# A retention and convolution mixer: gate projection and head norm by channels, adaLN folds in pairs, and two adaLN units moved from VectorE to TensorE

## What was changed

The gate projection g now comes after v, is computed with channels on partitions, in four blocks, and its blocks stand between other work. The mean over the head is taken out of v on VectorE (`center_v`) before v is used, so the retention output has no mean left; that output is computed with channels on partitions too, by 16 matmuls with v as the weights in place of 24 with the weighted scores as the weights. The variance comes from a matmul with the matrix of group means. The eight transposes before the output projection go away, and silu and norm are applied on VectorE in `gate_y`. Units 6 and 7, and 8 and 9, of `ada_w` are folded in pairs. Units 10 and 11 are multiplied on TensorE between pieces of the output projection, where VectorE summed them before, and are folded there; the vector goes straight into `gate_ffn`. In the first stage the transposes of x and the folds come one step earlier. Some declarations are left out of the diff.

```diff
-    used = ("q", "k", "h", "c", "b", "g", "v")
+    used = ("q", "k", "h", "c", "b", "v", "g")
...
-    BY_DVE = range(4, 12)
+    BY_DVE = range(4, 10)
...
-            return part_done, u + 1
+            return part_done, u + 1 if u < 4 else u - 5
...
             sp.wait_ge(weighted_ready, H)
-            sp.wait_ge(g_ready, 1)
             load_first_gate(1)
...
-            pool.wait_ge(fold_read, 12)
-            nc.gpsimd.tensor_tensor(gate_ffn[:, :], gate_fold[:, :], gate_ffn[:, :], ALU.add).then_inc(gate_ready, 1)
...
-                if u >= 2:
+                if u == 11:
+                    pe.wait_ge(part_read, u)
+                elif u >= 2:
                     pe.wait_ge(part_read, u - 1)
...
+            def fold_pair(u):
+                pe.wait_ge(part_read, u + 2)
+                pe.wait_ge(fold_read, u)
+                both = part[:, :, :].rearrange("p a c -> p (a c)")
+                for j in range(KD):
+                    last = mm(ps_fold[:, j:j + 1], both[:, j::KD], ones[:, 0:1], start=True, stop=True)
+                last.then_inc(fold_done, 2)
...
+            def channel_block(name, dst, m):
+                w = unit(("win", column_sets.index(name)))
+                for j in range(KD):
+                    last = mm(dst[:, m * S:(m + 1) * S], w[:, j, m * P:(m + 1) * P], hT[:, j, :],
+                              start=(j == 0), stop=(j == KD - 1))
+                return last
...
-            def apply_v(h):
-                w = weighted[h]
-                y0 = ps_q[:, h * DH:(h + 1) * DH]
-                y1 = ps_q[:, RW + h * DH:RW + (h + 1) * DH]
-                mm(y0, w[:, 0:P], v_sb[:, 0, h * DH:(h + 1) * DH], start=True, stop=True)
-                mm(y1, w[:, P:S], v_sb[:, 0, h * DH:(h + 1) * DH], start=True, stop=False)
-                mm(y1, w[:, S:S + P], v_sb[:, 1, h * DH:(h + 1) * DH], start=False, stop=True).then_inc(pv_done, 1)
-
-            def conv_means():
-
-                pe.wait_ge(convsq_ready, 1)
-                pe.wait_ge(weighted_ready, H)
+            def apply_v(m):
+                for h in (2 * m, 2 * m + 1):
+                    lo = 64 * (h % 2)
+                    mm(ps_q[lo:lo + 64, m * S:(m + 1) * S], v_sb[:, 0, h * DH:(h + 1) * DH], weighted[h][:, 0:S],
+                       start=True, stop=False)
+                for h in (2 * m, 2 * m + 1):
+                    lo = 64 * (h % 2)
+                    last = mm(ps_q[lo:lo + 64, m * S + P:(m + 1) * S], v_sb[:, 1, h * DH:(h + 1) * DH],
+                              weighted[h][:, S:S + P], start=False, stop=True)
+                return last
+
+            def group_means(src, done):
                 for i in range(2):
                     last = mm(ps_s[:, i * 512:(i + 1) * 512], conv_groups[:, :],
-                              b_sb[:, 2 * i:2 * i + 2, :].rearrange("p m s -> p (m s)"), start=True, stop=True)
-                last.then_inc(convms_done, 1)
-
-            ada(0)
-            for u in range(1, 4):
+                              src[:, 2 * i:2 * i + 2, :].rearrange("p m s -> p (m s)"), start=True, stop=True)
+                last.then_inc(done, 1)
+
+            for u in range(4):
                 ada(u, partials(u))
-                fold_unit(u - 1)
-                if u >= 2:
-                    last = turn_x(u - 2, TT, banks(2, 4))
-            last.then_inc(xT_done, 1)
-            fold_unit(3)
+                if u < TT:
+                    last = turn_x(u, TT, banks(2, 4))
+                    if u == TT - 1:
+                        last.then_inc(xT_done, 1)
+                fold_unit(u)
...
             pe.wait_ge(k_ready, 2 * TT)
             win_channels("c", ps_q)
-            fold_unit(6)
             pe.wait_ge(qT_ready, 1)
             turn(k_rot, kT_done)
             pe.wait_ge(h_read, 1)
             win_channels("b", ps_p)
-            fold_unit(7)
+            fold_pair(6)
             pe.wait_ge(kT_ready, 1)
             scores(0)
             scores(1)
             pe.wait_ge(u_ready, 1)
-            win_tokens("g", ps_q, between=lambda: (scores(2), scores(3)))
+            win_tokens("v", ps_q, between=lambda: (scores(2), scores(3)))
             scores(4)
             scores(5)
-            fold_unit(8)
+            pe.wait_ge(b_ready, 1)
+            channel_block("g", ps_p, 0)
             scores(6)
             scores(7)
-            pe.wait_ge(b_ready, 1)
-            win_tokens("v", ps_p, between=conv_means)
-            fold_unit(9)
-            pe.wait_ge(g_read, 1)
+            channel_block("g", ps_p, 1).then_inc(g_first, 1)
+            pe.wait_ge(convsq_ready, 1)
+            pe.wait_ge(weighted_ready, H)
+            group_means(b_sb, convms_done)
             pe.wait_ge(v_ready, 2)
-            for h in range(H):
-                apply_v(h)
+            for m in range(CT4):
+                last = apply_v(m)
+            last.then_inc(pv_done, 1)
+            channel_block("g", ps_p, 2)
+            pe.wait_ge(ysq_ready, 1)
+            pe.wait_ge(convroot_ready, 1)
+            group_means(y_root, gnvar_done)
+            channel_block("g", ps_p, 3).then_inc(win_done, 1)
+            fold_pair(8)
 
             wo = [unit(("wout", 0)), unit(("wout", 1))]
             pe.wait_ge(yT_conv, 1)
...
                         last = project(n, t, k)
                     last.then_inc(wout_done, 1)
 
+            pe.wait_ge(gnroot_ready, 1)
             project_conv(0, 0)
+            ada(10)
             project_conv(0, 1)
-            pe.wait_ge(centered, 1)
+            ada(11)
+            pe.wait_ge(y_copied, 1)
             project_conv(1, 0)
-            pe.wait_ge(yret_ready, 1)
-            pe.wait_ge(fold_read, 10)
-            for m in range(CT4):
-                for t in range(TT):
-                    last = nc.tensor.transpose(ps_yT[:, m * S + t * P:m * S + (t + 1) * P],
-                                               q_rot[:, t, m * P:(m + 1) * P], ident[:, :])
-            last.then_inc(yretT_done, 1)
+            fold_unit(10)
             project_conv(1, 1)
-            pe.wait_ge(yT_ret, CT4)
+            fold_unit(11)
+            pe.wait_ge(yret_ready, 2)
...
-            fold_unit(10, ps_s[:, 0:U])
...
-            pe.wait_ge(shift_read, 1)
-            fold_unit(11, ps_s[:, U:2 * U])
...
-            act.wait_ge(win_done, win_turn["g"])
-            nc.scalar.activation(g_silu, tokens(ps_q), ACT.Exp, scale=-1.0).then_inc(g_exp, 1)
-            nc.scalar.copy(g_raw, tokens(ps_q)).then_inc(g_read, 1)
-            act.wait_ge(v_first, 1)
-            nc.scalar.copy(v_sb[:, 0], ps_p[:, 0:RW]).then_inc(v_ready, 1)
+            act.wait_ge(g_first, 1)
+            nc.scalar.activation(g_work[:, 0:2, :], channels(ps_p)[:, 0:2, :], ACT.Exp, scale=-1.0).then_inc(g_exp, 1)
             act.wait_ge(convms_done, 1)
             nc.scalar.activation(b_sb, channels(ps_s), ACT.Sqrt, bias=eps_col[:, 0:1]).then_inc(convroot_ready, 1)
-            act.wait_ge(win_done, win_turn["v"])
-            nc.scalar.copy(v_sb[:, 1], ps_p[:, RW:2 * RW]).then_inc(v_ready, 1)
-            act.wait_ge(centered, 1)
-            nc.scalar.activation(k_rot, q_rot, ACT.Square).then_inc(centered_sq, 1)
-            act.wait_ge(gnvar_ready, 1)
-            nc.scalar.activation(groups[:, 2, :], groups[:, 1, :], ACT.Sqrt, bias=eps_col[:, 1:2],
-                                 scale=1.0 / DH).then_inc(gnroot_ready, 1)
-            act.wait_ge(yretT_done, 1)
-            for m in range(CT4):
-                nc.scalar.activation(yT(m), ps_yT[:, m * S:(m + 1) * S], ACT.Copy,
-                                     scale=small_cols[:, m:m + 1]).then_inc(yT_ret, 1)
+            act.wait_ge(pv_done, 1)
+            nc.scalar.copy(y_ret, channels(ps_q)).then_inc(y_copied, 1)
+            act.wait_ge(y_copied, 1)
+            nc.scalar.activation(y_root, y_ret, ACT.Square).then_inc(ysq_ready, 1)
+            act.wait_ge(gnvar_done, 1)
+            nc.scalar.activation(y_root, channels(ps_s), ACT.Sqrt, bias=eps_col[:, 1:2]).then_inc(gnroot_ready, 1)
+            act.wait_ge(win_done, win_turn["g"])
+            nc.scalar.activation(g_work[:, 2:4, :], channels(ps_p)[:, 2:4, :], ACT.Exp, scale=-1.0).then_inc(g_exp, 1)
+            part_copy(10)
+            part_copy(11)
...
-            act.wait_ge(fold_done, 11)
-            nc.scalar.copy(gate_fold[:, 0:U], ps_s[:, 0:U]).then_inc(fold_read, 1)
...
-            act.wait_ge(fold_done, 12)
-            nc.scalar.copy(gate_fold[:, U:D], ps_s[:, U:2 * U]).then_inc(fold_read, 1)
...
+            def fold_pair_out(u):
+                dve.wait_ge(fold_done, u + 2)
+                tt(modcol[:, {6: 2, 8: 3}[u], :], ps_fold[:, 0:KD], mod_bias[:, u // 2, :], ALU.add).then_inc(fold_read, 2)
...
-            fold_read_out(6)
             dve.wait_ge(u_ready, 1)
             for m in range(CT4):
                 conv(m)
             ada_sums(7)
-            fold_read_out(7)
+            fold_pair_out(6)
             weigh(0)
```

(96 more changed lines are left out.)

## What the kernel has to compute

```python
mod = jax.nn.silu(c) @ ada_w[l] + ada_b[l]                  # (1, 6*1024)
shift_m, scale_m, gate_m, shift_f, scale_f, gate_f = jnp.split(mod[:, None, :], 6, axis=-1)
h = rms_norm(x, norm_mix_g[l]) * (1.0 + scale_m) + shift_m
proj = h @ w_in                                             # 7 blocks of 512 columns
q, k, v, g, b_gate, c_gate, h_conv = jnp.split(proj, ...)
scores = jnp.einsum('bhncd,bhnmd->bhncm', qc, kc) * d_intra[None, :, None]
y_ret = retention(q, k, v, positions)                       # 8 heads of 64
y_ret = (y_ret - mean(y_ret)) * rsqrt(var(y_ret) + 1e-5)    # per token and head
y_ret = silu(g) * y_ret * beta_ret
y_conv = rms_norm(b_gate * conv(c_gate * h_conv)) * beta_conv   # per group of 64
x = x + gate_m * (jnp.concatenate([y_ret, y_conv], -1) @ w_out)
h = rms_norm(x, norm_ffn_g[l]) * (1.0 + scale_f) + shift_f
x = x + gate_f * hier_moe(h, ...)     # router, then gate, up and down of 32 experts
out = rms_norm(x, norm_final_g)
```

## Where the time went without the edit

| | before |
|---|---|
| median of 3 executions | 673.21 us (671.49 to 675.83) |
| the profiled execution, time and span | 671.8 us, 670.0 us |
| TensorE busy | 491.7 us (73%) |
| VectorE busy | 199.8 us (30%) |
| ScalarE busy | 63.1 us (9%) |
| bytes moved by DMA, mean rate | 247.93 MB, 370 GB/s |
| chain that ended last | DMA 47%, PE 44% |
| VectorE reciprocal of 128x512, mean | 3352 ns (x8) |
| VectorE unit sum (L1080 to L1083), one step | 752 ns (x48) |

### Its profile

The page is one execution under the profiler, slowest core; times in us unless marked ns, Lnnn a source line. Parts: engine busy times, 40 slices in busy tenths (PEclk is TensorE's granted clock), DMA queues, the critical chain, the costliest instruction groups (busy, mean ns, idle before and its releaser), DMA issues.

```text
span 670.0 us, 6559 instructions
## 1 busy us (share of the span) xinstructions
PE 491.7 (73%) x2683; PEld 232.2 (35%) x2683; DVE 199.8 (30%) x335; ACT 63.1 (9%) x131; POOL 12.9 (2%) x56
## 2 busy tenths in 40 slices
PE   2899999999997984585675548657744965783574
PEld 0454788558454541141132114113211411241121
DVE  1055647784856422021110202021120202112002
ACT  3131010120122110010000001000000100011002
POOL 3020000000001000000000000000000000000000
PEclk9779999997899897798679789767978877697888
DMA  9999994886479499999999999999999999999994
GB/s 312 387 300 386 326 350 152 310 317 247 157 309 397 170 422 422 422 422 422 422 420 420 421 422 421 422 423 418 423 422 422 421 422 422 420 423 422 421 406 163
DMA packets 53840, 247.93 MB, mean 370 GB/s; under 512 B 5667, under 2 KB 5691, under 8 KB 29758
## 3 DMA queue, kind: packets, MB, share of 16 engines
q1 hardware_dynamic: 53822, 247.68, 92.4%
HBM read 246.63 MB, written 1.05 MB: 370 GB/s over the span
## 4 chain that ended last, share of the span: by engine, by line
DMA 47%; PE 44%; SPq 4%; DVE 3%; issue 1%; ACT 1%; DVEq 0%; ACTq 0%
DMA ring<-in_expert_w_up 19%; DMA late_gate<-in_expert_w_down 14%; DMA arena<-in_expert_w_gate 10%; PE ps L558 9%; PE ps L757 7%; PE ps L571 6%; PE ps L784 5%; PE ps L658 4%; PE ps L744 3%; DMA ring<-in_ada_w 3%; PE ps L548 2%; DMA arena<-in_expert_w_down 2%; PE ps L750 2%; SPq L443 1%; PE ps L533 1%
## 5 line engine op out<-in xcount | busy, mean ns | idle before, releaser
L757 PE MATMUL ps<-ring,arena 128*32 128x512 f32 x768 | 157.6, 791 | 108.1 <-issue 66.5
L757 PEld LDWEIGHTS ps<-ring,arena 128*32 128x32 f32 x768 | 41.5, 140 | 221.7 <-issue 221.6
L784 PE MATMUL ps<-late_gate,arena 128*32 128x512 f32 x480 | 68.2, 719 | 39.8 <-DMA late_gate<-in_expert_w_down 31.7
L757 PE MATMUL ps<-arena 128*32 128x512 f32 x256 | 72.6, 722 | 0.0
L558 PE MATMUL ps<-ring,late_gate 128*128 128x512 f32 x128 | 58.3, 612 | 1.7 <-ACT late_gate L924 1.7
L784 PEld LDWEIGHTS ps<-late_gate,arena 128*32 128x32 f32 x480 | 18.8, 128 | 83.9 <-issue 82.3
L1378 DVE TENSOR_SCALAR arena<-arena 128x512 f32<-128x512 f32 x8 | 3.4, 427 | 139.0 <-ACT arena L1005 139.0
L571 PE MATMUL ps<-late_gate,ring 128*128 128x256 f32 x192 | 41.9, 379 | 0.0
L1391 DVE TENSOR_TENSOR arena<-ps,gate_ffn 128x1024 f32<-128x1024 f32 x7 | 8.6, 1225 | 107.2 <-PE ps L784 107.2
L571 PEld LDWEIGHTS ps<-late_gate,ring 128*128 128x128 f32 x192 | 36.3, 190 | 5.3 <-issue 0.5
L1082 DVE SCALAR_TENSOR_TENSOR part<-ring,cvec,part 128x512 f32<-128x512 f32 x48 | 36.1, 752 | 1.7
(11 more groups left out here) (226 smaller groups left out, 345.6 us busy)
## 6 DMA issues: line engine op xcount, KB each, us to landing
ring<-in_expert_w_up SPq DMA_DIRECT2D x32, 2048.0 KB, 32.5
late_gate<-in_expert_w_down SPq DMA_DIRECT2D x30, 2048.0 KB, 14.6
ring<-in_expert_w_gate SPq DMA_DIRECT2D x16, 2048.0 KB, 17.9
arena<-in_expert_w_gate SPq DMA_DIRECT2D x16, 2048.0 KB, 22.3
ring<-in_ada_w SPq DMA_DIRECT2D x12, 2048.0 KB, 11.9
ring<-in_w_in SPq DMA_DIRECT2D x7, 2048.0 KB, 11.4
ring<-in_w_out SPq DMA_DIRECT2D x2, 2048.0 KB, 9.8
ring<-in_expert_w_down SPq DMA_DIRECT2D x4, 512.0 KB, 15.7
```

What stands on the lines that cost most here:

```text
L757: last = mm(dst[SLOTS * k:SLOTS * (k + 1), :], xgT[:, j, SLOTS * k:SLOTS * (k + 1)], w[2 * h + k // 2][:, k % 2, jj, :], start=(j == 0), s ...
L784: last = mm(ps_xy[SLOTS * k:SLOTS * (k + 1), n * 512:(n + 1) * 512], hidT[:, j, SLOTS * k:SLOTS * (k + 1)], w(k), start=(j == 0), stop=(j ...
```

## On the chip

Change in run time: +0.61%.

| | before | changed |
|---|---|---|
| median | 672.38 us (20 executions) | 676.78 us (20 executions, 671.26 to 681.16) |
| ratio, 95% interval | | 1.0061 [1.0037, 1.0084] |
| the profiled execution, time and span | 671.8 us, 670.0 us | 672.64 us, 670.9 us |

The changed kernel is slower by 0.6%, where 666.7 us were forecast. The profiled execution is one of its fastest. A second profile, of an execution of 676.48 us near the median, is therefore read beside it in the first experiment.

A forecast was written before the change was run, and what follows sets the result against it. TensorE bounds the kernel up to the first expert matmul, then expert loads at full rate, so the end moves with TensorE's gain. Savings on folds, applying v, projection and transposes, less added work, give about -6: 666.7 us, range 662.0 to 671.5.

The forecast's parts named there:

- the sum: TensorE's gains and added work before the first expert matmul at 223.03 us, together about -6 us.
- the reordered first stage: Start of the kernel: earlier folds wait for copies about as long as they save, 0 to -1 us.
- the two limits: TensorE almost without a gap up to the first expert matmul, then expert loads at full rate to the end.
- the mixer's sum: TensorE's savings on folds, applying v, output projection and transposes, against added means, units 10 and 11 and their folds.
- Paired folds: In the mixer: four single folds at 2.01 us become two paired ones, -4.0 us.
- took the low clock away: Output projection: its first 12 matmuls, stretched to 12.22 us where 16 later took 13.75, would gain 1.9 us.
- Applying v: In the mixer: 10.2 us at a granted clock of 0.69 becomes 5.2 us, less if heads overlap; -5.3 us.
- The units on TensorE: Units 10 and 11, between output-projection pieces: 1.7 us each, +3.5 us.
- the folds and means: Means of squares +1.7 us; folds of units 10 and 11 +1.7 us, of which 0.9 comes off behind the residual.
- The new gating chain on VectorE: About 11 us, with two reciprocals of 3.35, hidden behind 19 us of projection and units.
- The named danger: Low clock over gate blocks, units and output projection, or these wait for group norm: about 677 us; slower had chance 0.08.

The follow-up runs named there:

- the first experiment: The changed kernel run once more with no edit, for a second profile: 677.66 us median, ratio 1.0085 to the kernel before.

## Review

### Why the prediction was wrong

**The main cause lay outside the sum: GpSimd starts late, and the new first stage cannot absorb it.** The forecast was 5.7 us less than before; 4.4 us more were measured. Its sum took the start of the kernel as unchanged and priced the reordered first stage at 0 to -1 us; that step failed. The kernel before ended GpSimd's work with a plain add; the change drops it, so that the last GpSimd instructions are three broadcasts. The next execution's first `affine_select` then comes behind 8.9 us in which GpSimd issues nothing (10.68 us instead of 2.01 us), the constants are late, and TensorE's first unit starts at 19.1 us instead of 13.0. With one spare GpSimd add of 128x8 behind the broadcasts, and nothing else changed, the `affine_select` was back at 2.01 us and the kernel took 668.66 us instead of 677.66, a ratio of 0.9944 to the kernel before in place of 1.0085. So by the medians some 9 of the 10 us between forecast and result hang on this one instruction.

That the gap is the load of another library is inferred, as the trace names nothing in it. Two things speak for it. The gap at the start comes and goes with the kind of GpSimd's last instruction, in all eight profiles. And where the spare add is put behind the broadcasts, it stands inside the same execution behind 10.6 to 11.7 us without an instruction, in all three profiles that have it. The Trainium skill, "GPSIMD Engine Reference", section 2.1 Instruction dispatch, says that the first call into a freshly loaded kernel pays a load of about 6 us "with no visible profile instruction"; the runs agree with the kind and show more, 8.9 to 10.2 us at the start.

**By the medians the late load costs nothing in the old order of the first stage, and 9 us in the new one.** Ratios to the kernel before, with their intervals; the library is late where GpSimd's last instruction is a broadcast, and in place where the spare add follows:

| changed kernel | library in place | library late |
|---|---|---|
| first stage in the old order | 1.0007 [0.9981, 1.0032] | 0.9993 [0.9963, 1.0023] |
| first stage in the new order | 0.9944 [0.9913, 0.9975] | 1.0085 [1.0059, 1.0112] |

The prediction held that TensorE is busy almost without a gap up to the experts. In the first stage it is not: in the kernel before, TensorE waited 1.66 and 0.19 us for weights behind its first unit, and units 2 and 3 took 3.04 and 3.57 us. With the add moved to VectorE in that kernel and the library late, those waits were gone, units 2 and 3 took 1.85 us each at the full clock, and the late start of 6.4 us was gone by the q projection (40.31 us against 41.06). The new order had used up this slack: with the library in place TensorE waits for no weights behind its first unit there, and the q projection starts at 38.84 us. So a late start passes through, to 43.17 and 46.32 us in two profiles. Other suspects are small. The last two folds wait some 0.7 us each for a copy in the new order, but they do so with the library in place too, and the transposes waited less than 0.1 us for their rows. A scale operation of VectorE met the broadcasts of GpSimd and took 1.07 and 0.81 us in place of 0.18. With the library in place the new order is worth about 4 us by the medians, with the library late it costs about 6. How much of either is waiting and how much is where the low clock falls, the traces do not settle: with the old order and the library late, the one profile of the changed kernel has its q projection at 44.60 us.

**Right: the two limits.** That the end moves with TensorE's arrival at the first expert matmul held: the remainder from there to the end was 447.0 us before, 447.5 and 447.2 in the changed kernel, 447.7 with the library restored.

**Wrong: the mixer's sum, about -5 us up to the residual.** With the library in place the stretch from the q projection to the third residual took 151.8 us, against 153.4 before: -1.6. The terms:

- Paired folds were put at the 2.01 us of a single one. They take 3.59 us. A fold is sixteen records, each with one moving column: 0.126 us a record where the weights have 64 columns, 0.224 us where they have 128. Two pairs in place of four folds give 0.9 us, not 4.0. This is the term that was missed by most.
- Behind the first pair the clock falls: the first half of v, the same matmuls as its second half of 7.06 us, took 8.1 to 8.8 us in every profile with pairs. Behind the second pair the first piece of the output projection took 3.5 us in two profiles and 5.2 to 6.5 in four. The forecast took the low clock away with the old form of applying v and put none back. That the pair brings the low clock is not shown: no run had the pairs undone, and in the kernel before with its add moved, half a projection behind a single fold took 8.76 us as well.
- Applying v was priced at 5.2 us and took 2.75, from 10.2; the forecast's own terms give -5.0, where it wrote -5.3, and -7.5 was measured. Some 4.9 us of that is the clock, by an estimate: in the kernel before with its add moved, some matmuls of the old form took 0.22 us each at the full clock, which makes 5.3 us for all 24, and others 0.43 at the low one. The other 2.6 us come as two heads go to different columns of the array and overlap. The Trainium skill, "TensorEngine Tiling (Array Packing)", section Key Properties, says that different tiles can load and multiply in parallel, and the trace agrees: 16 matmuls took 2.75 us, where one behind the other is an estimated 5.2 us.
- The units on TensorE cost 1.85 us each, against 1.7 expected, the folds and means came as priced, and the four blocks of g took 14.4 us where the two halves of the last projection took 13.9. The new gating chain on VectorE fitted behind TensorE's work, as forecast: in the first profile of the changed kernel it ended at 180.2 us, and TensorE needed it at 188.3.

**Missed on both sides of the router.** The change's last Exp of the gate puts a Sqrt table load of 1.28 us between residual and norm, and the logits behind it ran at the low clock (5.3 to 5.9 us in four of five profiles, 3.66 in one, where they took 3.59 before). With the Sqrt table loaded ahead the stretch from the third residual to the gather fell from 22.6 to 19.7 us in the trace; the times, 0.9930 of the kernel before with it and 0.9944 without, do not tell the two kernels apart. In the other direction, dropping GpSimd's add frees VectorE: in the kernel before, a router operation of 0.19 us took 2.11 us while the add ran. The Trainium skill, "GPSIMD Engine Reference", section 1 Specifications, lists the memory interfaces as shared with VectorE, "with two SBUF inputs" among the cases of contention; the trace agrees, as the stretched operation has two inputs in on-chip memory, and a reduction with one input, issued in the same 2.35 us, took its usual 0.17.

**The named danger was not what happened.** The prediction's strongest way to slower gave about 677 us, and the median is 676.78; that agreement is luck. It had 40 us of gate blocks, units and output projection stretched by a quarter, 10 us. In the profile near the median the gate blocks took 3.65 us each and the units 1.85, both at the full clock, TensorE did not wait for the group norm, and only the first piece of the output projection was stretched, by 2.7 us.

**The balance.** The changed kernel's profile near its median against the profile before: +2.1 us up to the q projection, +1.9 to the third residual, +1.9 to the gather, and -1.3 in the gather, whose clock was low in both, for less long after; 4.6 us together, as the first expert matmul moved from 223.03 to 227.62 us. The medians are 4.4 us apart. With the library in place that matmul began at 218.68 us, 4.4 us before the old one. Against that profile the late start accounts for 4.3 us up to the q projection, and most of the remaining difference is where the low clock fell.

### What to carry to other kernels

When an instruction leaves an engine's stream, look at the start of the next execution's trace too, and not only at where the instruction stood. Here a GpSimd stream that ended with a broadcast was followed by a late start, and one that ended with an add was not, so let the last GpSimd instruction be of the kind that the first ones are. Price a matmul with one moving column by the columns of its weights (0.126 us a record for 64, 0.224 for 128), so pairing two half-wide folds into a full one saves almost nothing. Before work is put closer together at the start of a kernel, list which late inputs it now depends on, and which waits it used up that would have absorbed a late one.

### What the runs showed of the hardware

- The GpSimd gap at the start was 8.9, 9.0, 9.3 and 10.2 us by the chain, in the four profiles whose program ended GpSimd's work with a broadcast, and absent in the other four. In the three of those with a spare add behind the broadcasts, 10.6 to 11.7 us without an instruction stood before that add.
- A late start need not cost its length: 6.4 us later, the same first stage ended 0.75 us earlier, since it then ran without waits for weights and mostly at the full clock.
- A GpSimd add on 128x1024 held a VectorE operation on 128x16 with two inputs for 2.11 us, where it takes 0.19; a reduction with one input was not held. In the changed kernel one of 128x8 took 1.07 us at 44.00 us beside a GpSimd broadcast, where it took 0.17 before.
- Executions of one kernel differ by where the low clock falls: 3.54 or 6.28 us for the same eight records of the output projection, 3.84 or 5.47 us for the gather.
